# Hybrid S5/attention trunk: the remainders of gate-weight halves 2 and 3 are made by GpSimd behind its last cosine product

## The diff under test

POOL gets two more instructions, behind its seven cosine products and ahead of the memsets of `kk` and `vpad`: the remainders of halves 2 and 3. Each waits for the `whi` of its half and for the remainder before it, so that the count `lo_split` stays in order. DVE loses both, and in the loop of the gate it waits once until all four remainders are counted before it makes that of half 4.

```
@@ gpsimd, behind the loop over the cosine products
+            for k in (2, 3):
+                pool.wait_ge(sem("hi_split"), H_GLU + k + 1)
+                pool.wait_ge(sem("lo_split"), H_GLU + k)
+                tt(wlo[:, k, :, :], raw[:, k, :, :], whi[:, k, :, :], ALU.subtract).then_inc(sem("lo_split"), 1)
@@ vector, in the loop over s
                 if s < CT:
                     scan(s)
-                if s == CT:
-                    split_lo(dve, 2)
-                if s > CT:
-                    split_lo(dve, 3)
                 if s >= 2:
                     s5_gelu(s - 2)
@@ vector, in the loop of the gate
+                if j == 0:
+                    dve.wait_ge(sem("lo_split"), H_GLU + RING)
                 split_lo(dve, H_GLU + j + RING)
```

## What the kernel has to compute

```
def s5_mixer(h, ...):
    u = h @ w_in                                     # 272 x 1024
    x_t = Abar x_{t-1} + Bbar u_t                    # complex, diagonal, per group: a scan over tokens
    y = Re(C x) + d_skip * u
    g = gelu(y)
    z = g * sigmoid(g @ w_glu + b_glu)               # the gate: w_glu is 1024 x 1024
    return z @ w_out
```

## The kernel as it stood

| | us |
|---|---|
| median of three runs | 1950.28 |
| the three runs | 1947.81, 1950.28, 1952.10 |
| the profiled execution, its own time | 1950.09 |
| its span, first to last instruction | 1948.1 |
| PE busy (share of the span) | 1936.7 (99%) |
| DVE busy | 1182.2 (61%) |
| ACT busy | 888.8 (46%) |
| POOL busy | 58.0 (3%) |
| mean granted clock of TensorE | 0.997 |

### Profiler output for the unedited kernel

One profiled execution on the slowest core, in us unless ns is written; L12 is line 12 of the kernel. 1 busy time (PEld: TensorE's weight loads), 2 busy tenths in 40 slices (PEclk: granted clock), 3 DMA queues, 4 the chain that ended last, 5 costly groups with the idle time before them and its releaser, 6 DMA issues.

```text
span 1948.1 us, 34652 instructions
## 1 busy us (share of the span) xinstructions
PE 1936.7 (99%) x14141; PEld 1789.2 (92%) x14141; DVE 1182.2 (61%) x1294; ACT 888.8 (46%) x1083; POOL 58.0 (3%) x66
## 2 busy tenths in 40 slices
PE   9999999999999999999999999999999999999999
PEld 7889999999999999999998999888888888888887
DVE  7997654545454545454778877655655556555555
ACT  5635533334433344333555665544444534344443
POOL 4220000000000000000000100000000000000000
PEclk8999999999999999999999999999999999999999
DMA  6235596555556555555554445566656565665664
GB/s 164 78 102 191 167 235 180 178 174 173 175 175 179 175 173 174 176 176 177 164 167 146 130 151 179 169 196 185 193 174 203 175 202 186 184 195 177 201 187 159
DMA packets 196747, 338.08 MB, mean 174 GB/s; under 512 B 19560, under 2 KB 38632, under 8 KB 196536
## 3 DMA queue, kind: packets, MB, share of 16 engines
q1 hardware_dynamic: 182632, 332.21, 55.7%
q10 hardware_dynamic: 12896, 2.83, 1.1%
q0 software_dynamic: 1088, 1.06, 0.2%
HBM read 333.48 MB, written 2.14 MB: 172 GB/s over the span
## 4 chain that ended last, share of the span: by engine, by line
PE 95%; DVE 3%; ACT 1%; issue 1%; DMA 0%; SPq 0%; ACTq 0%; DVEq 0%
PE acc L297 52%; PE acc L454 18%; PE acc L413 12%; PE acc L416 6%; PE acc L747 1%; PE acc L731 1%; PE acc L469 1%; DVE wlo L279 1%; PE acc L1013 0%; PE acc L1018 0%; PE acc L999 0%; PE acc L982 0%; PE acc L705 0%; PE acc L875 0%; DVE z L1686 0%
## 5 line engine op out<-in xcount | busy, mean ns | idle before, releaser
L279 DVE TENSOR_TENSOR wlo<-raw,whi 128x1024 fp32r<-128x1024 f32 x608 | 738.3, 1223 | 573.3 <-ACT whi L274 572.9
L274 ACT ACTIVATE whi<-raw 128x1024 fp32r<-128x1024 f32 x608 | 639.4, 1059 | 903.4 <-PE acc L297 533.0
L413 PE MATMUL acc<-hg,whi 128*128 128x512 f32 x1024 | 279.8, 395 | 0.0
L297 PE MATMUL acc<-hg_hi,whi 128*128 128x272 f32 (+1 forms) x1344 | 223.4, 288 | 0.3 <-DVE wlo L279 0.2
L297 PE MATMUL acc<-hg_hi,wlo 128*128 128x272 f32 (+1 forms) x1344 | 221.5, 287 | 0.0
L297 PE MATMUL acc<-hg_lo,whi 128*128 128x272 f32 (+1 forms) x1344 | 221.0, 286 | 0.0
L413 PEld LDWEIGHTS acc<-hg,whi 128*128 128x128 f32 x1024 | 175.2, 188 | 23.5 <-DVE var L364 0.2
L297 PEld LDWEIGHTS acc<-hg_hi,whi 128*128 128x128 f32 x1344 | 188.3, 188 | 4.1 <-issue 3.0
L297 PE MATMUL acc<-a_hi,wlo 128*128 128x272 f32 x1152 | 191.8, 289 | 0.0
L297 PE MATMUL acc<-a_lo,whi 128*128 128x272 f32 x1152 | 191.2, 288 | 0.0
L297 PE MATMUL acc<-a_hi,whi 128*128 128x272 f32 x1152 | 190.8, 287 | 0.0
(11 more groups left out here) (332 smaller groups left out, 1639.5 us busy)
## 6 DMA issues: line engine op xcount, KB each, us to landing
raw<-in_mlp_w SPq DMA_DIRECT2D x512, 512.0 KB, 3.8
raw<-in_attn_w_qkv SPq DMA_DIRECT2D x40, 512.0 KB, 4.0
raw<-in_attn_w_o SPq DMA_DIRECT2D x32, 512.0 KB, 4.0
raw<-in_s_w_in SPq DMA_DIRECT2D x16, 512.0 KB, 3.6
raw<-in_s_w_out SPq DMA_DIRECT2D x16, 512.0 KB, 4.6
raw<-in_s_w_glu SPq DMA_DIRECT2D x8, 512.0 KB, 3.7
xs<-in_x SPq DMA_DIRECT2D x8, 256.0 KB, 8.0
bias_w<-bias_by_distance ACTq DMA_DIRECT2D x2, 1024.0 KB, 12.0
```

The source lines that it names most:

```text
L274: nc.scalar.activation(whi[:, k, :, :], raw[:, k, :, :], ACT.Copy).then_inc(sem("hi_split"), 1)
L279: nc.vector.tensor_tensor(wlo[:, k, :, :], raw[:, k, :, :], whi[:, k, :, :], ALU.subtract).then_inc(sem("lo_split"), 1)
L297: m = nc.tensor.matmul(o, w[:, k, t, 128 * n:128 * n + 128], xx[:, kt + t, cols], start=first and t == 0 and j == 0 and not (packed and n ...
L413: nc.tensor.matmul(acc[:, 4 * bset + n, :], whi[:, k, t, 128 * n:128 * n + 128], hg3[:, :, kt + t, REAL], start=first and t == 0, stop=Fal ...
```

## Timing with the edit

The kernel needs nearly the same time, 0.22% more.

| | before | changed |
|---|---|---|
| median of 20 runs each, us | 1949.11 | 1953.66 |
| lowest and highest, us | 1946.74, 1952.10 | 1950.25, 1958.33 |
| ratio, 95% interval | | 1.0022 [1.0016, 1.0028] |
| profiled execution, its span, us | 1950.09, 1948.1 | 1953.98, 1952.0 |

The changed kernel is slower by 0.22%, some 4.3 us (3.1 to 5.5), clear of noise and just above the 0.2% that the prediction took as the bound.

A forecast was written before the change was run, and what follows sets the result against it. PE, busy 99% of the span, was taken as the bound, its start of half 3 deciding. -0.77 (DVE relieved) + 1.86 + 1.88 (POOL holding up DVE) makes 2.97 us later: 1953.2 us, range 1950.2 to 1956.6.

The forecast's parts named there:

- The collisions: POOL's two remainders hold up DVE instructions with two SBUF inputs: `zs` of tile 7 by 1.86 us, `gt` by 1.88.
- interval to half 3: From tile 7's scans on DVE to PE's first matmul of half 3: 2.97 us longer.
- How long the other engine is held: Of two colliding DVE and POOL instructions, the second stands until the first is through, less 0.14 us.
- The gain of 0.77 us: Taking both remainders off DVE's chain brings PE's start of half 3 forward: 0.20 plus 0.57 us.
- The price on POOL: One remainder on POOL takes 2.35 us, with ends of 2.08 and 2.64.
- Rival 3: A remainder with fp32r output is slow on POOL; at twice the price the sum is 7.7 us; chance 0.07.
- Rivals 1 and 2: POOL and DVE get along, -0.77 us, chance 0.10; or POOL starts during DVE's scan, sum 2.15 us, chance 0.10.
- rival 4: PE's clock falls after its stops around half 3; one 4 us slice at half clock makes the sum 7; chance 0.05.
- within 0.2%: Whole kernel's time changes by less than 3.9 us, counted as no change; chance 0.72.
- The absolute time: Whole kernel: 1953.2 us, 2.97 us on top of the earlier median of 1950.28.

The follow-up runs named there:

- p_write: Changed kernel with POOL's two remainders replaced by memsets of the same `wlo` slots, so POOL writes but reads nothing; ratio to before 0.9998.
- p2_only: Changed kernel with only the remainder of half 2 on POOL, that of half 3 back in its old place on DVE; ratio to before 1.0002.
- p3_only: Changed kernel with only the remainder of half 3 on POOL, that of half 2 back on DVE; ratio to before 1.0009.
- p_copy: Changed kernel with POOL's two remainders replaced by copies of raw to `wlo`, one SBUF input in place of two; ratio to before 1.0008.
- p_pieces: Changed kernel with each remainder on POOL cut into four instructions of 128x256; ratio to before 1.0016.
- pool_gap: Changed kernel with half 2's remainder back on DVE; POOL makes half 3's, but only after `gt` of tile 6; ratio to before 0.9995.

## Review

### Why the prediction was right, and where a size was off

**The collisions.** Forecast: `zs` 1.86 us late, measured 2.53 in place of 0.72, 1.81. Forecast: `gt` of tile 6 1.88 late, measured 2.40 in place of 0.44, 1.96. Forecast for the interval to half 3: 2.97 more, measured 2.96. That the collisions of two readers of SBUF are the cause is shown from four sides: it goes when POOL only writes (p_write), each collision goes with its remainder (p2_only, p3_only), it shortens with POOL's instruction (p_copy, p_pieces), and instructions that read PSUM are not held up (pool_gap). So the engines do not meet only at semaphores, as the section on the chip has it: VectorE and GpSimd also meet where both read SBUF.

**How long the other engine is held.** `zs` ended at 132.88 + 2.53 = 135.41, so its work, if it took the usual 0.72 us, began at 134.69, 0.14 before POOL's recorded end of 134.83: the same 0.14 as in the earlier trace rows.
The Trainium skill's page "SBUF — State Buffer" (section "SBUF: two separate sides") has the pair held for the whole instruction; by the recorded times it is 0.14 us less, and for the sum the measurement decides. Records of neighbouring instructions on one engine overlap by some 0.1 us too, so whether POOL lets go early or its record merely ends late stays open.

**The gain of 0.77 us** from leaving DVE measured 0.75 with POOL out of the way (p_write).

**The price on POOL.** 2.35 us estimated, 2.40 measured; output in fp32r costs at most the 0.05 us between them. Rival 3 falls.

**Rivals 1 and 2 fall.** POOL and DVE do not get along, and POOL does not get in during a scan: its first remainder took 3.08 us.

**The step that failed** is how rival 4 was set. I made the clock an alternative to the forecast, with a chance of 0.05 and a price of 4 us. It came on top of the collisions, and at 1.54 us: the clock was low only while half 3 ran. The price was worked out wrongly as well: a slice of 4 us at half the clock holds 2 us of work at the full one, so it costs 2 us and not another 4. Over the 3.9 us from 144.44 the granted clock is 0.56, which by this working is 1.7 us. With it the sum is 2.96 + 1.54 = 4.50 us, which fits the measured 4.3 (3.1 to 5.5); 2.97 lies just outside that interval. So the effect was forecast too small by a third, and the chance of 0.72 for "within 0.2%" was too high for it. A wait of 2.9 us on an engine that is otherwise never idle should have had its clock in the sum.

**The absolute time** of 1953.2 is closer to 1953.66 than it deserves: the three runs before had a median of 1950.28 and the twenty one of 1949.11. The missing 1.5 us of the clock and the 1.2 us too many of the base cancel.

### What to carry to other kernels

Work moved from VectorE to an idle GpSimd is not free because GpSimd is idle: find which VectorE instructions with two SBUF inputs come due while it runs. The first of them stands until GpSimd's instruction is nearly through: 1.81 and 1.96 us here for one of 2.40, 0.59 us where it came due late (pool_gap). Under VectorE instructions that read PSUM, or when GpSimd only wrote, nothing was held up; a remainder behind everything urgent was not tried. And when TensorE's stop is for one of several operands, first look at whether it must wait for all of them before it starts: in the profile that was worth more here than any place found for the remainders.

### What the runs showed of the hardware that was not expected

The granted clock does not go by the length of the longest stop alone. In p3_only PE stood 0.80 us ahead of half 2 and 1.94 us ahead of half 3 and kept 1.00; in p_pieces it stood 0.30, 0.62 and then 1.77 us, and half 3 ran at the lower level. What tells them apart stays open.

The start of the kernel differs from execution to execution. Tile 7's scans begin anywhere from 126.84 to 132.11 us in eleven profiles, though nothing ahead of them was changed. The granted clock between 20 and 40 us is 0.91 in the five that begin by 129.45, 0.76 to 0.79 in the five from 129.73 to 131.06, and 0.74 in the one at 132.11. The two go together; no run shows which causes which, nor how much of the scatter of the runs it makes.

Cutting an instruction up costs something on GpSimd: the shortest of the pieces of 128x256 in p_pieces took 0.73 us, where a quarter of the whole remainder's 2.40 would be 0.60.
